# An encoder block on eight cores: reordered GpSimd queue, a third gather slot, a rewritten threshold search, and the embedding product in the last stage alone

**Trace summary.** How to read it: one execution, slowest core, us unless ns; L and a number is a source line. 1 busy time by engine, 2 the same in 40 slices (tenths; PEclk the granted TensorE clock), 3 DMA queues, 4 the chain that set the end, 5 groups by cost and what they waited for, 6 DMA issues and landing times.

```text
span 2000.9 us, 26299 instructions; the slowest of 8 cores (1954.0 to 2000.9 us)
## 1 busy us (share of the span) xinstructions
PE 1671.3 (84%) x8730; PEld 789.1 (39%) x8730; DVE 787.8 (39%) x1146; ACT 603.3 (30%) x904; POOL 738.9 (37%) x672
## 2 busy tenths in 40 slices
PE   4965999968665999834589999979799897959997
PEld 2433444434332444421244444434344343423333
DVE  4527344444253444456712222212122121226776
ACT  4103223344013333311632222212122121216665
POOL 4366311023466011025033636536355353412332
PEclk9976799979886999955789999989899898979999
DMA  9667979672989999879028999999999999854553
GB/s 236 103 115 105 129 121 184 140 226 74 113 110 124 128 163 155 203 219 345 9 65 231 259 263 286 293 263 279 260 285 277 272 281 278 214 135 146 187 193 120
DMA packets 204067, 379.61 MB, mean 190 GB/s; under 512 B 30592, under 2 KB 111872, under 8 KB 203392
## 3 DMA queue, kind: packets, MB, share of 16 engines
q1 hardware_dynamic: 108000, 272.41, 43.1%
q0 software_dynamic: 95936, 105.53, 37.7%
HBM read 352.60 MB, written 120.59 MB: 236 GB/s over the span
## 4 chain that ended last, share of the span: by engine, by line
PE 49%; DMA 25%; DVE 7%; POOL 7%; issue 7%; ACT 3%; SPq 1%; POOLq 0%; DVEq 0%; ACTq 0%
PE ps L670 14%; PE ps L1012 6%; PE ps L985 6%; PE ps L963 5%; PE ps L968 5%; DMA we<-w 5%; DMA stage<-w_exp_down 4%; DMA stage<-w_exp_up 4%; PE ps L813 4%; DMA acc_scr<-xtC 3%; PE ps L792 2%; POOL we L415 2%; DMA stage<-w_exp_gate 2%; DMA V<-v_scr 2%; DMA xg<-h_scr,idxT 2%
## 5 line engine op out<-in xcount | busy, mean ns | idle before, releaser
L670 PE MATMUL ps<-hT,WA 128*128 128x512 bf16 x1792 | 439.6, 402 | 36.6 <-ACT upad L1058 18.1
L415 POOL CAST we<-stage 128x2048 bf16<-128x2048 f32 x120 | 235.0, 1968 | 171.7 <-DMA stage<-w_exp_up 91.8
L670 PEld LDWEIGHTS ps<-hT,WA 128*128 128x128 bf16 x1792 | 180.1, 102 | 260.5 <-issue 111.9
L963 PE MATMUL ps<-xgT,we 128*128 128x512 bf16 x1024 | 246.6, 384 | 25.1 <-DMA we<-w 23.0
L968 PE MATMUL ps<-xgT,we 128*128 128x512 bf16 x1024 | 242.2, 379 | 0.0
L1568 DVE TENSOR_TENSOR hidT<-ps,sge 128x512 bf16<-128x512 f32 x128 | 88.5, 692 | 383.9 <-PE ps L968 368.7
L985 PE MATMUL ps<-we,hidT 128*128 128x512 bf16 x1024 | 232.2, 383 | 4.8 <-DVE hidT L1568 4.6
L610 POOL DMA_INDIRECT acc_scr<-ye,idxT x64 | 101.0, 1579 | 266.0 <-DVE ye L1575 245.1
L1187 ACT ACTIVATE sge<-ps 128x512 f32<-128x512 f32 x128 | 76.4, 597 | 388.5 <-PE ps L963 385.6
L963 PEld LDWEIGHTS ps<-xgT,we 128*128 128x128 bf16 x1024 | 100.6, 99 | 150.2 <-issue 33.1
L432 POOL TENSOR_SCALAR st<-st 128x1 f32<-128x1 f32 x64 | 16.6, 260 | 378.8 <-ACT h2t L1068 325.9
(11 more groups left out here) (196 smaller groups left out, 2053.4 us busy)
## 6 DMA issues: line engine op xcount, KB each, us to landing
stage<-w_exp_gate SPq DMA_DIRECT2D x40, 1024.0 KB, 21.6
stage<-w_exp_up SPq DMA_DIRECT2D x40, 1024.0 KB, 15.0
stage<-w_exp_down SPq DMA_DIRECT2D x40, 1024.0 KB, 13.0
we<-w SPq DMA_DIRECT2D x18, 2048.0 KB, 31.4
xtA<-x SPq DMA_DIRECT2D x32, 512.0 KB, 9.6
xtC<-x SPq DMA_DIRECT2D x32, 512.0 KB, 12.1
acc_scr<-xtC SPq DMA_DIRECT2D x32, 512.0 KB, 7.7
x<-acc_scr SPq DMA_DIRECT2D x32, 512.0 KB, 3.4
```

Source lines behind the costliest of these rows:

```text
L415: e.tensor_copy(out=WE[ex % 2][c // 4][:, 2 * (c % 4):2 * (c % 4) + 2, :], in_=stage[ch % NST][:]).then_inc(sem["wc"], 1)
L670: r = e.matmul(psf(bank), lhsT=WA[:, j, k, :], rhs=hT[:, k, b * 512:(b + 1) * 512], start=(k == 0), stop=(k == 7))
L963: r = e.matmul(psf(2 + f % 2), lhsT=Wg[:, k, f * 128:(f + 1) * 128], rhs=xgT[sl][:, k, :], start=(k == 0), stop=(k == 7))
```

**Starting point.**

| | before |
|---|---|
| time, median of 3 runs | 2020.78 us (2019.8 to 2199.36) |
| profiled execution: time / span | 2002.49 us / 2000.9 us |
| spans of the cores | 1954.0 to 2000.9 us |
| granted TensorE clock of the cores | 0.901 to 0.917 |
| busy share PE, DVE, ACT, POOL | 84%, 39%, 30%, 37% |
| DMA tenths, slices 23 to 34 (1100 to 1700 us) | 9, nearly throughout |
| TensorE in the last stage, by line: L1012, L1022, L1013, L997 | 123.6 + 32.9 + 24.8 + 20.3 = 201.6 us |
| VectorE in the last stage: L1610, L1599, L1615, L1593 | 41.1 + 40.9 + 39.2 + 22.1 = 143.3 us |
| GpSimd powers of 128x1 in the last stage: L624, L629 | 1337 ns, 539 ns each |

**Task.**

```python
h = rms_norm(x, norm1_g);  z = h @ w_in                       # [glu_a | glu_b | pool_in | gates]
gates  = sigmoid(z[..., c3:] + b_gate)
y_conv = silu(layer_norm(depthwise31(a * sigmoid(g)))) @ w_conv_out
y_pool = per_group(window_mean(u) - u) @ w_pool * pool_scale
x = x + (gates[..., :D] * y_conv + gates[..., D:] * y_pool) @ w_out
# experts: each of 16 takes its 256 best tokens of each sequence
aff = softmax(rms_norm(x, norm2_g) @ w_router);  top_val, top_idx = top_k(aff.T, 256)
ye = (silu(xg @ w_gate) * (xg @ w_up)) @ w_down * top_val;  x = x.at[top_idx].add(ye)
# per-layer embedding
g = sigmoid(rms_norm(x, norm3_g) @ w_ple_gate + b_ple_gate)
e = rms_norm(p @ w_ple, ple_norm_g)
x = x + g * e
return rms_norm(x, final_g)
```

**Modification.**

- Mixing: GpSimd's wait for the fourth block of `V2`, with the transfers behind it, moves to after the convolution norm's root. Gate products have a counter of their own (`gp`); those of the first column block alternate between PSUM banks 2/3 and 4/5 and run earlier, around the transposes of the normalised convolution.
- Selection: the embedding product and its squares are left out here, with the loads of `pTall` and `Wple0`. The candidate's update is rewritten.
- Experts: three gather slots, each gather one expert earlier. Copies of converted weights are issued from ScalarE's queue, no longer from SyncE's; the early load of four chunks of the next expert on SyncE goes.
- Last stage: ScalarE squares the embedding product of each tile, GpSimd takes the root and multiplies the sigmoid by the norm's gain `pgb`. VectorE no longer scales `Wple`.

```diff
 # GpSimd, mixing
-                for i in range(4):
+                for i in range(3):
                     e.wait_ge(sem["v2"], 16 * (i + 1))
...
                 e.tensor_tensor(out=lrs[:, ln], in0=lrs[:, ln], in1=mhalf[:, 0:8], op=ALU.pow).then_inc(sem["lnr"], 1)
+            e.wait_ge(sem["v2"], 16 * (4 * s + 4))
+            if s == 0:
+                e.dma_start(out=Wout[:].rearrange("p k c -> p (k c)"), in_=w_out).then_inc(sem["wol"], 16)
+                for pos in range(3):
+                    convert(pos)
 # TensorE, mixing
             gate_products(0, 0)
+            gate_products(0, 1)
             for g in range(4):
...
+                if g % 2 == 1:
+                    gate_products(0, 2 + g // 2)
...
-                    if b + j > 0:
+                    if b >= 1:
                         gate_products(b, j)
                     branch_products(b, j)
+                    if b == 0 and 1 <= j < 5:
+                        gate_products(0, j + 3)
 # TensorE, selection
-        e.wait_ge(sem["epw"], 16)
         for k in range(NSTEP):
             e.wait_ge(sem["rb"], k + 1)
             e.matmul(psf(4)[:, 0:1], lhsT=sameq[:], rhs=cntT[:], start=True, stop=True).then_inc(sem["rn"], 1)
-            if k >= 4:
-                i = (k - 4) // 2
-                embed(i, k % 2, 2 * (i % 2), i - 1)
 # VectorE, selection
-            count(ALU.is_ge)
-            rstep(e.tensor_scalar(out=tmpT[:], in0=total, scalar1=CAP - 0.5, scalar2=0.5 if bit < 23 else 1.0, op0=ALU.is_ge, op1=ALU.subtract))
-            rstep(e.scalar_tensor_tensor(out=candT[:], in0=tmpT[:], scalar=steps[:, bit - 1:bit], in1=candT[:], op0=ALU.mult, op1=ALU.add))
+            begin_count(ALU.is_ge)
+            step_col = steps[:, bit - 1:bit]
+            rstep(e.scalar_tensor_tensor(out=lowT[:], in0=step_col, scalar=-0.5 if bit < 23 else -1.0, in1=candT[:], op0=ALU.mult, op1=ALU.add))
+            end_count()
+            rstep(e.scalar_tensor_tensor(out=tmpT[:], in0=total, scalar=CAP - 0.5, in1=step_col, op0=ALU.is_ge, op1=ALU.mult))
+            rstep(e.tensor_tensor(out=candT[:], in0=tmpT[:], in1=lowT[:], op=ALU.add))
 # GpSimd, experts
-            sl = ex % 2
-            if ex >= 2:
-                e.wait_ge(sem["trg"], 4 * (ex - 1))
+            sl = ex % 3
+            if ex >= 3:
+                e.wait_ge(sem["trg"], 4 * (ex - 2))
...
-            if ex >= 1 and ex + 1 < NE:
-                gather(ex + 1)
+            if ex >= 1 and ex + 2 < NE:
+                gather(ex + 2)
 # ScalarE, experts (was on SyncE, behind load_w of the next expert)
+        def load_converted(ex):
+            if ex == CONV[0]:
+                e.wait_ge(sem["wcv"], 32 * 3 * len(CONV))
+            for m in range(3):
+                e.wait_ge(sem["eu" if m < 2 else "dn"], 8 * (ex - 1))
+                e.dma_start(out=WE[ex % 2][m][:], in_=W16[m][nconv(ex), :, :].rearrange("(k p) f -> p k f", p=128)).then_inc(sem["wb%d" % m], 16)
...
         for ex in range(NE):
+            if ex + 1 in CONV:
+                load_converted(ex + 1)
 # ScalarE, last stage
+        def square_e(i):
+            e.wait_ge(sem["em"], i + 1)
+            if i >= 1:
+                e.wait_ge(sem["ee"], i)
+            e.activation(out=junk[1][:, 0:D].rearrange("p (h f) -> p h f", h=2), in_=ps[:, 6:8, :], func=AF.Square, scale=1.0 / 32,
+                         accum_out=er[:, i:i + 1]).then_inc(sem["ee"], 1)
 # GpSimd, last stage
+        def gain(i):
+            e.wait_ge(sem["sig"], i + 1)
+            if i == 0:
+                e.wait_ge(sem["pg"], 16)
+            e.tensor_tensor(out=gt[i % 2][:], in0=gt[i % 2][:], in1=pgb[:], op=ALU.mult).then_inc(sem["gtp"], 1)
+
+        def root_e(i):
+            e.wait_ge(sem["ee"], i + 1)
+            e.tensor_scalar(out=er[:, i:i + 1], in0=er[:, i:i + 1], scalar1=EPS, scalar2=1.0, op0=ALU.add, op1=ALU.mult).then_inc(sem["eem"], 1)
+            e.wait_ge(sem["eem"], i + 1)
+            e.tensor_tensor(out=er[:, i:i + 1], in0=er[:, i:i + 1], in1=mhalf[:, 0:1], op=ALU.pow).then_inc(sem["eer"], 1)
...
+            gain(i)
+            root_e(i)
 # VectorE, last stage
             e.wait_ge(sem["em"], i + 1)
-            e.wait_ge(sem["sig"], i + 1)
+            e.wait_ge(sem["gtp"], i + 1)
+            e.wait_ge(sem["eer"], i + 1)
             e.scalar_tensor_tensor(out=t2[s2][:].rearrange("p (h f) -> p h f", h=2), in0=ps[:, 6:8, :], scalar=er[:, i:i + 1],
```

More of the change, by code:

```diff
@@ L51 @@
                "xc0", "xc1", "xc2", "xc3", "x1s0", "x1s1", "x1s2", "x1s3", "h2s0", "h2s1"]
-            + ["wl%d" % i for i in range(NST)] + ["wcv", "wb0", "wb1", "wb2"] + ["xg0", "xg1", "sc0", "sc1", "sc2", "sc3", "wf"]
-            + ["%s%d" % (n, i) for n in ("fo",) for i in range(NF)] + ["gn", "ptc", "ept", "epw", "pg", "bp", "rtb", "rtq", "rtl", "hx"])
+            + ["wl%d" % i for i in range(NST)] + ["wcv", "wb0", "wb1", "wb2"] + ["xg0", "xg1", "xg2", "sc0", "sc1", "sc2", "sc3", "wf"]
+            + ["%s%d" % (n, i) for n in ("fo",) for i in range(NF)] + ["gn", "ptc", "pg", "bp", "rtb", "rtq", "rtl", "hx"])
 OP_SEMS = ["bar", "setup",
@@ L196, in build @@
     xg_at = em.cur
-    xg = [em.take("xg%d" % sl, [128, 4, HW], F32) for sl in range(2)]
+    xg = [em.take("xg%d" % sl, [128, 4, HW], F32) for sl in range(3)]
     xgT = [em.take("xgT%d" % i, [128, 8, 512], BF16) for i in range(2)]
@@ L203, in gate_value @@
     def gate_value(ex, q):
-        return xg[ex % 2][:, q, HD + ex:HD + ex + 1]
+        return xg[ex % 3][:, q, HD + ex:HD + ex + 1]
     rm = Bump(nc, base, xg_at, 206 * K)
@@ L235, in build @@
     sameq = rm.take("sameq", [128, 128], F32)
[L236 to L241, removed]
+    candT, baseT, tmpT, cntT, needT, lowT = [rm.take(n, [128, 1], F32) for n in ("candT", "baseT", "tmpT", "cntT", "needT", "lowT")]
     fw = Bump(nc, base, 8 * K, 56 * K)
@@ L347, in sp_program @@
         e.wait_ge(sem["ptc"], 16)
-        e.dma_start(out=pTall[:], in_=PTS).then_inc(sem["ept"], 16)
         for s in range(NSEQ):
@@ L361, in sp_program @@
             if ex in CONV:
[L362 to L368, removed]
                 continue
-            for c12 in range(NST if ex - 1 in CONV else 0, 12):
+            for c12 in range(12):
                 load_w(ex, c12)
@@ L412, in cast @@
             e.wait_ge(sem["wl%d" % (ch % NST)], 16 * (ch // NST + 1))
-            if ex == 1 and c == 8:
-                e.wait_ge(sem["ee"], 32)
             e.tensor_copy(out=WE[ex % 2][c // 4][:, 2 * (c % 4):2 * (c % 4) + 2, :], in_=stage[ch % NST][:]).then_inc(sem["wc"], 1)
@@ L524, in pool_program @@
                         load_gates(2 * i + 1)
-                    elif i == 2:
+                    else:
                         e.dma_start(out=Wco[:].rearrange("p k c -> p (k c)"), in_=w_co).then_inc(sem["wrest"], 16)
                         e.dma_start(out=Wpool[:].rearrange("p g c -> p (g c)"), in_=w_pool).then_inc(sem["wrest"], 16)
[L528 to L531, removed]
                     if 1 <= i < 3:
@@ L541, in pool_program @@
                             pool_block(s, i, bb)
-                e.dma_start(out=PTS, in_=p_in, max_dma_last_dim=2048).then_inc(sem["ptc"], 16)
-                for pos in range(11, 13):
-                    convert(pos)
             pool_block(s, 3, 0)
@@ L551, in pool_program @@
                 e.tensor_tensor(out=lrs[:, ln], in0=lrs[:, ln], in1=mhalf[:, 0:8], op=ALU.pow).then_inc(sem["lnr"], 1)
+            e.wait_ge(sem["v2"], 16 * (4 * s + 4))
[3 more added lines that the diff above has]
+                    convert(pos)
+            else:
+                e.dma_start(out=PTS, in_=p_in, max_dma_last_dim=2048).then_inc(sem["ptc"], 16)
+                for pos in range(10, 13):
+                    convert(pos)
             e.wait_ge(sem["xn"], 16 * s + 16)
@@ L577, in gather @@
                                      in_offset=bass.IndirectOffsetOnAxis(ap=idxT[:, q % 2, c:c + 1], axis=0)).then_inc(sem["xg%d" % sl], 16)
-        e.dma_start(out=Wple0[:].rearrange("p k f -> p (k f)"), in_=w_ple).then_inc(sem["epw"], 16)
         e.dma_start(out=lower[:], in_=lower_d).then_inc(sem["rtl"], 16)
@@ L588, in pool_program @@
         gather(1)
[L589 to L593, removed]
+        gather(2)
         for ex in range(NE):
-            if ex >= 1 and ex + 1 < NE:
-                gather(ex + 1)
+            if ex >= 1 and ex + 2 < NE:
+                gather(ex + 2)
             if ex >= 1 and ex + 1 < NE:
@@ L777, in gate_products @@
                     e.wait_ge(sem["ue"], 16 * s + 16)
[L778 to L783, removed]
+                bank = 4 if b == 0 and j % 2 == 1 else 2
+                back = 2 if b == 0 else 1
+                if J % 32 >= back:
+                    e.wait_ge(sem["gsa"], 2 * (J - back) + 1)
+                mm8(bank, 12 + j, b).then_inc(sem["gp"], 1)
+                if J % 32 >= back:
+                    e.wait_ge(sem["gsa"], 2 * (J - back) + 2)
```

(49 more changed lines are left out.)

**Predicted.** It took TensorE to bound the last stage and named no bound for the whole kernel. Four stage terms gave 2020.8 - 14 - 9 - 11 + 22 = about 2009 us; it predicted 2007 us, range 1960 to 2050.

**After the run.** The kernel now needs 8.1% more time.

The changed kernel takes 2183.95 us (median of 4 runs, 2173.18 to 2304.05) against 2020.29 us for the kernel before beside it: a ratio of 1.081, 95% interval 1.071 to 1.092. It is slower by about 164 us, where 2007 us was forecast, inside 1960 to 2050. In some executions of either kernel one die runs at a lower granted clock and the time is longer (2304.05 and 2199.36 us here); ratios and intervals are of the other executions.

What follows compares the result with a forecast made beforehand.

Steps and rivals of the forecast that it cites:

- Experts, forecast 11 us off: Experts: TensorE's 23.4 us of gather waits mostly go, some returning as waits for weights; 11 us off.
- a third gather slot: Experts: it removes most gather waits except the first gather's, out of 23.4 us in five waits.
- Mixing, forecast 14 us off: Mixing: TensorE's 18.2 us idle during VectorE's normalisation of the convolution output is mostly filled; 14 us off.
- the gate products ahead of the transposes: Mixing: three more gate products of about 3.5 us each go ahead of and between the transposes on TensorE.
- GpSimd's earlier root: Mixing: GpSimd computes the root before it waits for a transfer; part of the 14 us off.
- Selection, forecast 9 us off: Between mixing and experts: shorter waits and chain, against a VectorE operation a step that GpSimd casts can delay; 9 us off.
- the counts no longer wait for a weight: Selection: the counts no longer wait for the first copy of the embedding weight, 4.5 us.
- the embedding's squares leave the chain behind the counts: Selection: embedding squares, pieces of about 1.1 us, leave the chain behind the counts.
- Last stage, forecast 22 us on: Last stage: GpSimd's product slows VectorE and waits for square, root and scaling; 22 us on.
- the term of 0.7 us a tile: Last stage: time added per tile, with VectorE's 4.5 plus 2.3 us giving 6.8 us; 22 us in all.
- The start of 6.3 us a tile: Last stage: TensorE bounds it, its four groups summing to 201.6 us, 6.3 us a tile.
- The way to the other side: Last stage: longer chain and GpSimd's product set 8.5 us a tile, 70 us on, about 2063 us.

**Why the prediction was wrong: ScalarE and GpSimd were held by their own DMA issues.**

**Main cause.** The change moved the issue of the converted weights' copies, three of 2 MB for each of six experts, from SyncE to ScalarE. In five of the six experts ScalarE is held 21 to 30 us (6.6 us in the other one), 134.7 us in all before its SiLU, nearly all of it in the third of the three issues; TensorE then waits for the SiLU, 93.3 us. The expert stage went from 726.3 to 820.9 us. With the issue back on SyncE and all else changed it took 707.6 us, and the kernel was 2.2% slower than the one before (1.1 to 3.4%) instead of 8.1%. The kernel before, with the issue moved to ScalarE and SyncE's early loads of the next expert dropped as the change does, was 4.1% slower (2.9 to 5.2%), its experts 806.9 us, with a new wait of 91.1 us for the SiLU. That is both directions; the cause is shown. Why the third issue takes so long no run shows: it returned before any of the three transfers had landed.

**Experts, forecast 11 us off, measured 94.6 us on.** The forecast had a third gather slot shorten this stage, and that worked: the gather waits fell from 23.4 to 9.4 us. The step that failed is that the sum had no term for the issue on ScalarE, which costs 113 us (820.9 against 707.6 us). The duration of those issues, up to 22.9 us on SyncE, could have been read from the trace of before. There they held up no engine that computes.

**Mixing, forecast 14 us off, measured 28 us on.** The forecast took the gate products ahead of the transposes and GpSimd's earlier root as gains, and that held: TensorE's waits for `xh` (the normalised convolution) fell from 18.2 to 6.1 us. The step that failed is that the issues GpSimd now makes later stood in the sum at nothing. In the changed kernel the first weight conversions were issued at 188 us instead of 167 us, and at least one was still under way when the next was issued at 248.4 us (it landed 91.3 us after its issue); in the kernel before all had landed by 255 us, ahead of the next issue at 260.3 us. The first half of that next conversion then took 46.5 us to land instead of 17.4 us, and GpSimd issued the second half within 0.5 us of that landing, in both kernels. It stood 45.8 us there (16.7 us before), and 49.0 us at the same place of the second sequence, ahead of the root of a token tile. TensorE's wait for `h2t`, which needs that root, grew from 1.1 to 60.7 us. With GpSimd's old order put back alone, this wait was 2.6 us in the traced core, the mixing ended 40 us earlier, 12 us before that of the old kernel, and the kernel was 7.5% slower than the old one (6.2 to 8.8%) instead of 8.1% (7.1 to 9.2%). These intervals overlap, so it is the stage and the wait that show the cause; with the issuing queue back on SyncE as well, GpSimd's old order brought the kernel from 2.2% to 0.9% slower. It is the same mistake as in the experts, on another engine. That the second half waits for the first to land is read from the traces; no run tried it.

**Selection, forecast 9 us off, measured 3.3 us off.** The forecast had the counts no longer wait for a weight (4.5 us) and the embedding's squares leave the chain behind the counts. The first part held for less: the first round, which held that wait, went from 4.8 to 2.1 us (medians over the cores, as the next numbers). The other 30 took 80.8 us before and 80.5 us after: the candidate's update is an operation on 128x1 values that took 219 to 1728 ns before and 158 to 1428 ns after. In one round of the changed kernel a GpSimd cast and the update ended at 932.08 and 932.09 us:

```profile
930.19 1.89 POOL L401 CAST we<-stage 128x2048 bf16<-128x2048 f32 x1 [1.39 <-DMA stage<-w_exp_up]
...
930.76 1.33 DVE L1495 TENSOR_TENSOR candT<-tmpT,lowT 128x1 f32<-128x1 f32 x1
```

The Trainium skill, "SBUF — State Buffer", section "SBUF: two separate sides", describes the pair of ports that VectorE and GpSimd share as an exclusive lock held for a whole instruction; a VectorE operation with two inputs in SBUF, as this one, comes under it. In this round the trace agrees to 10 ns. The step that failed is the chain behind the counts: it did not get shorter (last count to the index lists 51.4 us before, 52.6 us after), although the squares had left it; which step took their place was not tried.

**Last stage, forecast 22 us on, measured 41.0 us on.** The mechanism was the one forecast, a product on GpSimd and a longer chain, and its size was off. The step that failed is the term of 0.7 us a tile, which was 1.15 us: VectorE's tiles stood 6.02 us apart before and 7.17 us after. GpSimd's product was taken at 2.3 us and took 2.79 us in the mean, 2.34 us at its shortest and 2.85 us in the steady tiles, where it starts while a VectorE operation is running. It was set against VectorE's busy time, while the trace shows a chain: the root stands behind the product in GpSimd's queue, and VectorE's copy for TensorE's next tile behind the three operations of which the first waits for the root. The start of 6.3 us a tile was a sum of TensorE's busy times, above the 6.02 us that a tile took. About 7 us more come from two of the first four tiles, 10.7 us each. Without the product the stage took 205.5 us (one run), so the product is 28.5 us of the 41, and the square with its root the other 12.5 us. How much of it another order of product and root would give back was not tried.

**The range.** The way to the other side that was forecast was a slower last stage alone, 70 us instead of 22; put into the sum that gives 2057 us, not the 2063 us that were written. With the issuing queue and GpSimd's order both put back, the kernel took 2024.6 us, 0.9% above the one before (0.5 to 1.2%), where 0.7% below was forecast. The two held engines account for the rest of the 8.1%. That the two numbers come so close is partly luck: in that kernel the mixing is 6 us shorter than before (14 were forecast), the selection 4 (9), the experts 17 (11), and the last stage is 41 us longer (22).

**Open.** With SyncE issuing in the changed kernel, four early loads of the next expert's weights, also on SyncE, cost 31 us (739.1 against 707.6 us), while the kernel before has them and takes 726.3 us. Whether the third slot's earlier gathers collide with them was not separated, and so neither was how much of the 19 us that the experts gained is the third slot's.

**What to carry to other kernels.**

Before a DMA issue moves to an engine that computes, read how long that issue takes where it stands: several large copies back to back held the issuer for 21 to 30 us here without any semaphore wait, and everything behind them in program order is late. Moving a burst of transfers later on GpSimd had the same effect on the next issue. For a stage in which engines pass a tile round, follow one tile through the queues in order, and take the time of a tile from the distance of two tiles, not from a sum of busy times.

**What the runs showed of the hardware.**

The third of three back-to-back issues of 2 MB copies took 20.97 us on ScalarE, after 0.39 and 0.96 us, and returned before any of the three had landed; over 18 issues the longest was 28.9 us on ScalarE and 22.9 us on SyncE. GpSimd, issuing converting copies of 2 MB of float32 each, stood up to 49.0 us at an issue; the long waits ended within 0.5 us of the landing of the copy issued before. A float32 product of 128x1024 took GpSimd 2.34 us at its shortest and 2.79 us in the mean of the last stage, against 1.28 us for VectorE's operations of that size. VectorE operations of 1.2 and 1.3 us took 3.1 and 3.4 us beside that product.
